# Experts in the order of their row counts, with 64 or 96 rows of slots each

### Which function is being tuned?

```python
def hier_moe(xn, w_rg, w_re, w_g, w_u, w_d):       # D_MODEL 1024, EXPERT_FF 512, 16 experts
        lg = (t @ w_rg).astype(F32)                 # 4 groups, the best one is taken
        gi = jnp.argmax(lg, axis=-1)
        ...
        top_p, top_i = lax.top_k(pe, MOE_TOPK)      # two of the group's four experts
        ...
        h = jax.nn.silu(jnp.einsum('nd,edf->nef', t, w_g)) * jnp.einsum('nd,edf->nef', t, w_u)
        h = h * gate[..., None].astype(h.dtype)
        return jnp.einsum('nef,efd->nd', h, w_d)
```

### What does the change do?

Each layer sorts experts 2 to 15 by their row counts, on the chip. Position 0 and 1 stay experts 0 and 1; positions 2 and 3 are the two fullest of the others. These four positions have 96 rows of slots (3 strips), the other twelve 64 (2 strips). The sorted order is written to `order_i`, from which SP's queue reads the number of each expert into a register and loads that expert's weights; the loop over the loads is unrolled. Routing has further VectorE operations for the rank, the first row of each block and the order. If an expert of a narrow position has more than 64 rows, or one of a wide position more than 96, the dense path runs, with its gates in the sorted order (`sort_gates`). The scratch of slots has 11 tiles of 128 rows instead of 14 to clear, and the load of one mask shares another semaphore.

```diff
+FIRST, WIDE = 2, 2
+STRIPS = [CAP // 32 if i < FIRST + WIDE else 2 for i in range(N_EXPERTS)]
+BEFORE = [sum(STRIPS[:i]) for i in range(N_EXPERTS + 1)]
+ALL_STRIPS, ST = BEFORE[N_EXPERTS], max(STRIPS)
+FITS = 32 * min(STRIPS)
...
# route_dve
-            step(dve.tensor_copy(counts, bank[1][:, 48:64]))
-            own(dve.tensor_reduce(most[:, 0:1], counts, AX_X, ALU.max))
+            step(dve.scalar_tensor_tensor(out=counts, in0=bank[1][:, 48:64], scalar=float(N_EXPERTS), in1=nth,
+                                          op0=ALU.mult, op1=ALU.subtract))
+            rest = counts[:, FIRST:]
+            step(dve.tensor_tensor(beats, rest.unsqueeze(1).to_broadcast([P, M, M]),
+                                   rest.unsqueeze(2).to_broadcast([P, M, M]), ALU.is_gt))
+            step(dve.tensor_reduce(rank_f[:, FIRST:], beats, AX_X, ALU.add))
+            own(dve.tensor_scalar(more, rank_f[:, :], float(WIDE), float(CAP - FITS), ALU.min, ALU.mult))
+            own(dve.tensor_scalar(full, rank_f[:, :], float(WIDE), float(FITS - CAP), ALU.is_lt, ALU.mult))
+            step(dve.scalar_tensor_tensor(out=first_row, in0=rank_f[:, :], scalar=float(FITS), in1=number[:, 0:N_EXPERTS],
+                                          op0=ALU.mult, op1=ALU.add))
+            own(dve.tensor_tensor(full, full, bank[1][:, 48:64], ALU.add))
+            step(dve.tensor_tensor(first_row, first_row, more, ALU.add))
             step(dve.tensor_tensor(place, bank[1][:, 0:48].rearrange("p (t e) -> p t e", t=3),
-                                   number[:, :].unsqueeze(1).to_broadcast([P, 3, 16]), ALU.add))
+                                   first_row.unsqueeze(1).to_broadcast([P, 3, 16]), ALU.add))
+            own(dve.tensor_reduce(most[:, 0:1], full, AX_X, ALU.max))
...
+            one = slice(0, 1)
+            step(dve.tensor_tensor(beats[one], rank_f[one, FIRST:].unsqueeze(1).to_broadcast([1, M, M]),
+                                   nth[one, 0:M].unsqueeze(2).to_broadcast([1, M, M]), ALU.is_equal))
+            step(dve.tensor_tensor(beats[one], beats[one], nth[one, FIRST:].unsqueeze(1).to_broadcast([1, M, M]), ALU.mult))
+            step(dve.tensor_reduce(full[one, FIRST:], beats[one], AX_X, ALU.add))
+            own.step_to(dve.tensor_copy(order_i[:, FIRST:], full[one, FIRST:]), sem("route_step"), 6 * l + 6)
...
# few_pe
                 if e:
-                    for s in range(ST):
+                    for s in range(STRIPS[e - 1]):
                         down(e - 1, 1 - e % 2, s)
                 if e < N_EXPERTS:
-                    gate_up(e, e % 2, 1)
-                    gate_up(e, e % 2, 2)
+                    for s in range(1, STRIPS[e]):
+                        gate_up(e, e % 2, s)
...
# few_act
-                act.dma_start(x_rows[0:CAP, par, :], x_dram[CAP * e:CAP * e + CAP, :]).then_inc(sem(f"x{par}_rows"), 16)
+                rows = 32 * STRIPS[e]
+                act.dma_start(x_rows[0:rows, par, :], x_dram[32 * BEFORE[e]:32 * BEFORE[e + 1], :]).then_inc(sem(f"x{par}_rows"), 16)
...
# moe_pe, moe_act, moe_dve
-            with pe.If(n <= CAP):
+            with pe.If(n <= FITS):
...
# experts_sp
-            with sp.Fori(1, N_EXPERTS // 2) as i:
-                for par in range(2):
-                    e = 2 * i + par
-                    sp.wait_ge(sem("gu_ready"), 4 * e - 4 + UP * l)
-                    expert_piece(sp, l, e, par, 0)
-                    expert_piece(sp, l, e, par, 1)
-                    sp.wait_ge(sem("down_done"), 8 * e - 8 + DN * l)
-                    expert_piece(sp, l, e, par, 2)
+            sp.wait_ge(sem("route_step"), 6 * l + 6)
+            for at in range(FIRST, N_EXPERTS):
+                par = at % 2
+                e = sp.value_load(order_i[0:1, at:at + 1], min_val=0, max_val=N_EXPERTS - 1)
+                sp.wait_ge(sem("gu_ready"), 4 * at - 4 + UP * l)
+                expert_piece(sp, l, e, par, 0)
+                expert_piece(sp, l, e, par, 1)
+                sp.wait_ge(sem("down_done"), 8 * at - 8 + DN * l)
+                expert_piece(sp, l, e, par, 2)
```

More of the change, by code:

```diff
@@ L40 @@
 CAP = 96
-ST = CAP // 32
-X_ROWS = 14 * P
+FIRST, WIDE = 2, 2
[3 more added lines that the diff above has]
+FITS = 32 * min(STRIPS)
+X_TILES = -(-(32 * BEFORE[N_EXPERTS - 1] + NT) // P)
+X_ROWS = X_TILES * P
+LAST_TILE = 32 * BEFORE[N_EXPERTS - 1] // P
+CLEARED = 2 * X_TILES - LAST_TILE
 EVEN_COLS = [0, 512, 3072, 3584, 4096, 1024, 1536, 2048, 2560]
@@ L85, in shape_constants @@
                masks=masks, before=before, causal=ok, earlier=np.triu(np.ones((P, P)), 1),
-               number=(CAP * np.arange(N_EXPERTS) + 1)[None, :].repeat(P, 0), ident=np.eye(P), ones=np.ones((P, P)))
+               number=np.concatenate([32 * np.array([BEFORE[min(e, FIRST)] for e in range(N_EXPERTS)]) + 1, np.arange(N_EXPERTS)])[None, :].repeat(P, 0),
+               ident=np.eye(P), ones=np.ones((P, P)))
     return {k: np.ascontiguousarray(v).astype(f) for k, v in out.items()}
@@ L614, in attention_pool @@
             pool.wait_ge(sem("turned"), 4)
-            pool.dma_start(maskp, d["c_maskp"]).then_inc(sem("maskp_loaded"), 16)
+            pool.dma_start(maskp, d["c_maskp"]).then_inc(sem("masks_loaded"), 16)
             load_dmat(pool, 0)
@@ L1071, in attention_dve @@
             ret.spread(0)
-            dve.wait_ge(sem("masks_loaded"), 32)
+            dve.wait_ge(sem("masks_loaded"), 48)
             dve.wait_ge(sem("stored"), 64)
@@ L1145, in build @@
         chosen, place = part(16920, 3, 16), part(16970, 3, 16)
-        counts = part(17020, 16)
+        counts, first_row, full, more = (part(17020 + 16 * i, 16) for i in range(4))
+        beats = part(15936, N_EXPERTS - FIRST, N_EXPERTS - FIRST)
+        at_rank = part(9400, N_EXPERTS, N_EXPERTS)
+        gate_at = part(9656, 3, N_EXPERTS)
         xn_tok = part(0, 3, D_MODEL)
@@ L1180, in route_pe @@
                 mm.then_inc(sem("moved"), 1)
-            pe.wait_ge(sem("route_step"), 5 * l + 3)
+            pe.wait_ge(sem("route_step"), 6 * l + 3)
             for t in range(4):
@@ L1189, in gate_rows_pe @@
         def gate_rows_pe(pe, l):
-            pe.wait_ge(sem("route_step"), 5 * l + 4)
+            pe.wait_ge(sem("gates_sorted"), 8 * l + 8)
             for t, n in ((0, P), (1, P), (2, NS)):
-                mm = pe.transpose(bank[0][0:16, P * t:P * t + n], gate_tok[0:n, t, :], ident[0:n, 0:n])
+                mm = pe.transpose(bank[0][0:16, P * t:P * t + n], gate_at[0:n, t, :], ident[0:n, 0:n])
             mm.then_inc(sem("gate_turned"), 1)
@@ L1222, in route_dve @@
             wide = lambda x, n=4: x.to_broadcast([P, 3, n])
+            nth, M = number[:, N_EXPERTS:], N_EXPERTS - FIRST
+            if l == 0:
+                own(dve.memset(rank_f[:, 0:FIRST], 0.0))
             def first_hot(eq, rem):
@@ L1234, in shifted_exp @@
                 step(dve.tensor_reduce(m, x, AX_X, ALU.max))
-                own.step_to(dve.tensor_tensor(ra, x, wide(m), ALU.subtract), sem("route_step"), 5 * l + i + 1)
+                own.step_to(dve.tensor_tensor(ra, x, wide(m), ALU.subtract), sem("route_step"), 6 * l + i + 1)
             def exp_sum_of(m, i):
@@ L1276, in route_dve @@
             dve.wait_ge(sem("routed"), 2 * l + 2)
-            step(dve.tensor_copy(counts, bank[1][:, 48:64]))
-            own(dve.tensor_reduce(most[:, 0:1], counts, AX_X, ALU.max))
+            step(dve.scalar_tensor_tensor(out=counts, in0=bank[1][:, 48:64], scalar=float(N_EXPERTS), in1=nth,
[10 more added lines that the diff above has]
+            step(dve.tensor_tensor(first_row, first_row, more, ALU.add))
             step(dve.tensor_tensor(place, bank[1][:, 0:48].rearrange("p (t e) -> p t e", t=3),
-                                   number[:, :].unsqueeze(1).to_broadcast([P, 3, 16]), ALU.add))
-            own.step_to(dve.tensor_copy(route_i[:, 0:1], most[0:1, 0:1]), sem("route_step"), 5 * l + 4)
+                                   first_row.unsqueeze(1).to_broadcast([P, 3, 16]), ALU.add))
+            own(dve.tensor_reduce(most[:, 0:1], full, AX_X, ALU.max))
             step(dve.tensor_tensor(place, place, chosen, ALU.mult))
+            own.step_to(dve.tensor_copy(route_i[:, 0:1], most[0:1, 0:1]), sem("route_step"), 6 * l + 4)
             step(dve.tensor_scalar(place, place, -1.0, None, ALU.add))
@@ L1356, in experts_act, with sort_gates, step @@
             over_experts(act, None, turn, 0)
+        def sort_gates(dve, l):
+            M = N_EXPERTS - FIRST
+            done = 8 * l
+            def step(ins):
+                nonlocal done
+                ins.then_inc(sem("gates_sorted"), 1)
+                done += 1
+                dve.wait_ge(sem("gates_sorted"), done)
+            hot = at_rank[:, 0:M, 0:M]
+            step(dve.tensor_tensor(hot, rank_f[:, FIRST:].unsqueeze(1).to_broadcast([P, M, M]),
+                                   number[:, N_EXPERTS:N_EXPERTS + M].unsqueeze(2).to_broadcast([P, M, M]), ALU.is_equal))
```

(84 more changed lines are left out.)

21 lines of the change are left out of this document (10 added, 11 removed).

### What did one profiled run look like?

The page is one execution under the profiler, slowest core; times in us unless marked ns, Lnnn a source line. Parts: engine busy times, 40 slices in busy tenths (PEclk is TensorE's granted clock), DMA queues, the critical chain, the costliest instruction groups (busy, mean ns, idle before and its releaser), DMA issues. The chain is left out here.

```text
span 1801.8 us, 36071 instructions
## 1 busy us (share of the span) xinstructions
PE 1563.0 (87%) x15115; PEld 1059.9 (59%) x15115; DVE 615.8 (34%) x1503; ACT 400.0 (22%) x1001; POOL 111.0 (6%) x187
## 2 busy tenths in 40 slices
PE   6999878888879498999954999999979959999995
PEld 3445656565556466666633766666647646666674
DVE  2250354544530311111114477777760121111112
ACT  1002254444530110110002333333321011101011
POOL 0002012222210100000020000000000010000001
PEclk9999898878989599999986999999979959999997
DMA  9284257757590679999981444444531279999993
GB/s 320 97 315 167 68 181 243 242 189 239 170 381 11 217 260 389 373 384 387 378 269 33 125 130 140 135 134 136 168 95 50 92 282 331 379 384 381 371 349 107
DMA packets 233395, 410.02 MB, mean 228 GB/s; under 512 B 14568, under 2 KB 103385, under 8 KB 233177
## 3 DMA queue, kind: packets, MB, share of 16 engines
q1 hardware_dynamic: 195952, 331.11, 52.2%
q0 software_dynamic: 14880, 48.98, 8.1%
q10 hardware_dynamic: 22396, 27.54, 5.1%
HBM read 365.95 MB, written 41.64 MB: 226 GB/s over the span
## 5 line engine op out<-in xcount | busy, mean ns | idle before, releaser
L1416 PE MATMUL bank<-ring,arena 128*32 128x256 f32 x6144 | 352.7, 386 | 34.9 <-issue 33.2
L1416 PEld LDWEIGHTS bank<-ring,arena 128*32 128x32 f32 x6144 | 243.0, 112 | 137.1 <-issue 53.8
L1932 PE MATMUL bank<-xnT,ring 128*128 128x320 f32 x768 | 217.5, 438 | 0.6 <-ACT catT L1874 0.6
L1932 PEld LDWEIGHTS bank<-xnT,ring 128*128 128x128 f32 x768 | 143.7, 191 | 63.1 <-issue 8.6
L1436 PE MATMUL bank<-ring,arena 128*32 128x256 f32 x3072 | 172.4, 380 | 5.2 <-issue 2.9
L1535 DVE TENSOR_TENSOR arena<-arena,bank 128x128 f32<-128x128 f32 x96 | 27.7, 288 | 385.3 <-ACT arena L1480 385.3
L1436 PEld LDWEIGHTS bank<-ring,arena 128*32 128x32 f32 x3072 | 116.7, 110 | 51.6 <-issue 10.3
L828 PE MATMUL bank<-ident,ring 128*128 128x128 f32 x512 | 92.5, 331 | 27.9 <-DVE ring L1004 11.7
L1480 ACT ACTIVATE arena<-bank 128x128 f32<-128x128 f32 x96 | 26.6, 277 | 372.4 <-PE bank L1416 372.4
L336 PE MATMUL bank<-ring,xnT 128*128 128x512 f32 x224 | 98.0, 595 | 0.0
L828 PEld LDWEIGHTS bank<-ident,ring 128*128 128x128 f32 x512 | 67.7, 166 | 48.8 <-DVE ring L1004 17.6
(11 more groups left out here) (359 smaller groups left out, 1911.0 us busy)
## 6 DMA issues: line engine op xcount, KB each, us to landing
ring<-in_w_expert_down SPq DMA_DIRECT2D x32, 2048.0 KB, 13.4
ring<-in_w_expert_gate SPq DMA_DIRECT2D x32, 2048.0 KB, 13.2
ring<-in_w_expert_up SPq DMA_DIRECT2D x32, 2048.0 KB, 19.1
ring<-in_cache_k SPq DMA_DIRECT2D x128, 256.0 KB, 3.3
ring<-in_cache_v POOLq DMA_DIRECT2D x128, 256.0 KB, 4.4
ring<-in_w_in_even SPq DMA_DIRECT2D x9, 2048.0 KB, 16.1
ring<-in_w_in_odd SPq DMA_DIRECT2D x16, 1024.0 KB, 10.2
arena<-x_slots ACTq DMA_DIRECT2D x32, 384.0 KB, 6.8
```

Of the source, the lines that this page charges most:

```text
L1416: mm = pe.matmul(bank[2 + s][pair_rows(p), 0:256].rearrange("p (q n) -> p q n", q=2), x_in[par][:, k, 32 * s:32 * s + 32], w[:, :, k, P * ...
L1932: mm = pe.matmul(bank[c % 3][:, 0:NT], w[:, k, P * (c % 4):P * (c % 4) + P], xnT[:, k, 0:NT], start=(k == 0), stop=(k == KC - 1))
```

### How fast was the old version?

| | |
|---|---|
| Time, median of 3 | 1804.06 us (1801.5 to 1805.66) |
| Span of the profiled execution | 1801.8 us |
| TensorE matmul busy | 1563.0 us (87%) |
| VectorE, ScalarE, GpSimd busy | 615.8, 400.0, 111.0 us |
| Bytes moved by DMA | 410.02 MB, 228 GB/s over the span |
| GB/s from 740 to 820 us and from 820 to 900 us (experts of layer 0) | 379 and 380 |
| TensorE matmul busy in the same two stretches of 80 us | 75.19 and 74.80 us |

### Faster or slower?

Run time went down by 1.2%.

The change takes 1779.82 us (median of four runs, 1773.62 to 1783.6) where the kernel before takes 1803.99 us. The ratio is 0.9883, with a 95% interval of 0.9846 to 0.9919: 15 to 28 us less. The profiled execution has a span of 1774.9 us, before 1801.8 us.

What follows compares the result with a forecast made beforehand. Two limits, weight loads and TensorE, stood almost level in the expert stage; weights would become the only one. Turns 7 us, end 7, less 1.3 for the sort and 1 for clock: 12 us a layer, about 25 in both, 1,779 us (1,764 to 1,793).

Steps and rivals of the forecast that it cites:

- the weights become the only limit: Expert stage: with 64 rows TensorE's share of a turn falls to about 12 us, no saving itself, because weight loads remain.
- A turn goes from 17.8 to 17.15 us: Expert stage, one expert's weights to the next's: a third less slot traffic, 0.26 of 7.08 MB, shortens each turn.
- TensorE's own share of a turn: Expert stage before the change: gate, up and down need 16.1 us, with short transposes about 17.4 us.
- 7 us a layer from the turns: Expert stage: the shorter turn, over eleven turns behind the four wide experts, saves 7 us a layer.
- 7 us at the end: After the last expert's weights land: one gate-and-up strip (3.56 us) and two of down (1.8 us each) fall away.
- 1 us for a lower clock: Tail of the expert stage: TensorE, waiting for weights, may run at a lower clock, so 1 us is taken off.
- 1.3 us a layer for the sort: Ahead of the scatter: about six more small VectorE operations of 0.2 us each lengthen the chain by 1.3 us.
- The strongest way to the other side: Expert stage: a third expert over 64 rows sends a layer's experts dense, 52 us a turn, about 2,350 us total.

### Why was the prediction right?

The forecast was 1,779 us within 1,764 to 1,793, and the kernel took 1779.82 us. The mechanism was the one that it named. The main cause of the measured 24 us has two parts of about the same size: twelve experts in each layer move a third less slot traffic over DMA engines that are full, and the last expert leaves TensorE a third less to do once no more weights are to come. With the slot traffic of before put back the kernel took 0.9952 of the time before, with the three strips of before put back on TensorE 0.9948, and the change takes 0.9883: each of the two alone takes back some 12 us of the gain. Most of the rest of TensorE's saved work, 99 us of busy time in all, became waiting for weights.

**"The weights become the only limit" of the time from one expert to the next held.** From 710 to 870 us the DMA share is 1.04 and the rate 382 GB/s both before and after, while TensorE's busy time fell from 146.5 to 122.0 us. The page "DMA: Bandwidth & Descriptors" of the Trainium skill, section Specifications, gives about 358 GB/s as the HBM limit of a core, half of what it gives for a stack that two cores share. The trace shows 382 on the one core that runs here, so that limit did not bind.

**"A turn goes from 17.8 to 17.15 us" was right in the step and wrong in the level.** A turn is the distance from one expert's weights to the next's, and the 17.8 us were read from two of them. The rate spoke against it: 7.08 MB in 17.8 us are 398 GB/s, where the kernel before moved 379 to 380 through the experts, which makes 18.7. Over nine turns, the weights stood 18.77 us apart before and stand 18.20 us apart now: 0.57 us less, where 0.65 were forecast for 0.26 MB fewer. With the slot traffic of before and the compute of the change they were 18.62 and 18.80 us apart in the two layers; with the traffic of the change and the compute of before, 18.24 and 18.48. So the bytes put back returned 0.42 of 0.57 us and 0.66 of 0.73, the compute put back 0.04 and 0.34: the bytes are the larger part in both layers.

TensorE's own share of a turn was put at 17.4 us, by adding its pieces. Where it waits for nothing, the kernel before takes 17.0 us from one expert to the next (871.33 to 888.30 us), since the pieces overlap a little. The two limits stood further apart than the forecast had them, which changes nothing in its sum.

**"7 us a layer from the turns" was a little low.** The stretch from the first gate-and-up to that of the last expert became 8.0 us shorter in layer 0 and 8.8 us in layer 1. With the traffic put back it lost 6.2 and 7.2 us of that; with the three strips put back, 0.9 and 5.0. The prediction set the part of TensorE's work here at nothing. The runs leave it 0.9 to 1.8 us in layer 0 and 1.6 to 5.0 in layer 1, by the order in which the two are put back, and one profile each does not settle it: two kernels with the same strips and bytes differ by 1.1 us in layer 1. That before, TensorE ran the last turns of a stage with almost no wait (0.17 us ahead of the last expert's weights in layer 0) goes with such a part.

**"7 us at the end", less 1 us for a lower clock, was 5.8 and 5.7.** The end runs from the last expert's first gate-and-up to its last down. The strips that fall away are 3.56 + 2 x 1.8 = 7.2 us. But the last expert's first strip took 5.05 us in layer 0 after 5.56 us of waiting, against 3.66 us before. The granted clock in that strip was 0.71 of the full 2.4 GHz, and 1.00 in the strips behind it: it ran partly at the lower of the two levels, 1.2 GHz. The prediction took off 1 us for this; it is 1.4. Where only the last two positions were narrow, TensorE waited 2.34 us at this place in layer 1, the strip took 3.66 us at a granted clock of 1.00, and the end was shorter by the full 7.1 us. In the other turns of the change, the granted clock from 710 to 870 us fell from 0.99 to 0.87; no loss of time shows there, since TensorE waits for weights anyway and DMA is as full as before. The page "TensorE: Matmul & The Clock Gate" of the Trainium skill, section "HAM oscillation — how this bites in real kernels", describes a kernel whose matmuls start at the low clock after each wait for DMA. The trace agrees for the longer waits, with 5.05 us for the strip behind 5.56 us of waiting, and not for each: behind 1.42 us the strip took 3.66. With only the last two positions narrow, the end was 18.6 and 17.2 us against 24.3, and the kernel took 0.9947 of the time before (0.9919 to 0.9974).

**"1.3 us a layer for the sort" held.** TensorE's idle time ahead of the first transposes of rows grew from 16.49 to 17.98 us in layer 0, and from 16.39 to 17.75 in layer 1. With the sort alone, all positions wide, the kernel took 0.9988 of the time before (0.9959 to 1.0018), so the cost drowns in the timing.

**A term was missing: the pick-up of the results became longer.** From the end of the last down to the first transposes of the picked rows it is 19.4 us in layer 0 instead of 16.8, and 11.4 us in layer 1 instead of 9.7. It goes with the short end: where the last positions were narrow, TensorE stood idle there for 18.65 to 20.28 us in layer 0 and 10.61 to 11.52 in layer 1, and with three strips at the end 16.39 to 17.03 and 9.65 to 9.77. What changes is what surrounds the last store of results, which the second of the two picks waits for. The timeline of layer 0 after the change:

```profile
908.03 0.98 POOL L1664 DMA_INDIRECT arena<-y_slots,slot_i  x1 [291.11 <-DMA y_slots<-arena]
...
909.87 1.85 ACTq L1546 DMA_DIRECT2D y_slots<-arena  x4
...
920.26 2.12 DVE L1637 TENSOR_SCALAR arena<-arena 128x1024 f32<-128x1024 f32 x3 [10.48 <-DMA arena<-y_slots,slot_i]
920.28 0.95 POOL L1668 DMA_INDIRECT arena<-y_slots,slot_i  x1 [8.79 <-DMA y_slots<-arena]
```

and before:

```profile
921.29 0.98 POOL L1607 DMA_INDIRECT arena<-y_slots,slot_i  x1 [300.95 <-DMA y_slots<-arena]
...
926.98 1.76 ACTq L1494 DMA_DIRECT2D y_slots<-arena  x4
...
934.76 0.95 POOL L1611 DMA_INDIRECT arena<-y_slots,slot_i  x1 [10.02 <-DMA y_slots<-arena]
```

The last store is issued 1.8 us after the first pick instead of 5.7 us, and the second pick starts 10.4 us after the store's issue instead of 7.8. The size of the store does not explain it: with the slot traffic put back, it stores three strips again and those 10.4 us are 11.2. That the store shares the engines with the first picks, and in layer 0 with the loads of the next layer's weights, is an argument from this order, and was not tried by itself.

**Sum.** By the trace: the stretch up to the last expert -8.0 and -8.8, the end -5.8 and -5.7, routing +1.5 and +1.4, pick-up +2.5 and +1.8 us, together -21 us, where the timed ratio says -21 (-15 to -28) and the forecast -25. The two small terms that the prediction lacked, TensorE's part of the stretch up to the last expert and the pick-up, go opposite ways, so that the forecast came within 1 us is in part luck; runs of the change alone spread over 10 us (1773.62 to 1783.6). The profiled span fell by 26.9 us; 4.9 of that lie ahead of layer 0's experts, where profiles of the other kernels differ by as much in either direction.

**The strongest way to the other side did not happen.** It was that a third expert beyond the first two has more than 64 rows, and all experts of the layer take the dense path, for about 2,350 us. Gate and up left 4608 records, which is 72 strips of 64, so no third expert had more than 64 rows in either layer and the dense path stayed unused.

### What carries over to other kernels?

When two limits stand close together (17.0 us of TensorE and 18.8 us of weights in a turn), cutting the work behind one of them is worth what the other still allows: here 99 us less of TensorE, with 6 MB less of slots, gave 24 us. Ask for each stretch what moves fewer bytes there, and what runs after the last transfer has landed; both halves of this gain were found so, and half of it needs only the last two positions. A period should be read from many intervals, not from two, and compared with the bytes and the rate, and a shorter end of a stage should be followed into the stores and picks behind it.

### What did the runs show of the hardware?

The rate of full DMA engines changed little with the work that TensorE had beside them: 382 GB/s from 710 to 870 us before and after the change, 385 with the slot traffic of before put back and 377 with the compute of before put back, all at a DMA share of 1.04. The granted clock went with TensorE's waits for weights: 0.99 before, 0.87 in the change, and 1.00 with the compute of before, in the same stretch. Within a turn, the first strip took 5.05 us behind a wait of 5.56 us and 3.66 us behind one of 1.42.
